# Where the block sums of a source are formed, and side loads in pieces

### What does this kernel compute?

```python
def _swiglu(x, w_gate, w_up, w_down):
    return (jax.nn.silu(x @ w_gate) * (x @ w_up)) @ w_down

# first_block, per layer
x = x + 0.5 * _swiglu(_rms_norm(x, norm_ffn1[l]), ...)
h = _rms_norm(x, norm_mix[l])
proj = (h @ w_in[l]).astype(jnp.float32)
...
x = x + mix @ w_out[l]
x = x + 0.5 * _swiglu(_rms_norm(x, norm_ffn2[l]), ...)

# second_block, per layer
x = x + mixer(h, ...)              # ends in @ w_out
x = x + conv_ffn(rmsnorm(x, g_ffn[l]), w_up[l], conv_w[l], conv_b[l], w_down[l])

def conv_ffn(h, w_up, conv_w, conv_b, w_down):
    ...
    a = sum(a_pad[:, j:j + T] * conv_w[j] for j in range(CONV_WIDTH_2)) + conv_b
    return (jax.nn.silu(a) * b) @ w_down
```

### Which lines change?

The sums of the source's blocks are no longer formed in the residual tiles. The scaled tiles are kept in a buffer of eight tiles (`fresh`, where the weights' block sums lie later), the residual tiles go in natural order, and in places 0 and 1 of the gated product, both straight, VectorE forms two chunks of sums each, every chunk in a buffer of its own. The pair in blocks at place 1 becomes straight in every gated product that opens a feed-forward network (3, 5, 7, 9 are left). The masks are loaded in four pieces, the large weights of the last mixer in two each, one piece or two at a time between weight tiles from place 3 on, where before all were issued at place 5.

```diff
-FIRST_BLOCKED, EARLY_BLOCKED, LATE_BLOCKED = (3, 5, 7, 9), (1, 3, 5, 7, 9), (0, 2, 4, 6, 8, 10)
+EARLY_BLOCKED, LATE_BLOCKED = (3, 5, 7, 9), (0, 2, 4, 6, 8, 10)
...
-        return self.masks[:, :], self.dram["masks"]
+        edges = [NCB * k // 4 for k in range(5)]
+        return [(self.masks[:, a:b], self.dram["masks"][:, a:b]) for a, b in zip(edges, edges[1:])]
...
-                    if i == 5 and p.beside:
-                        sp.wait_ge(rstd_ready, p.rstds)
-                        for to, src in p.beside:
+                    for k, (to, src) in enumerate(p.beside):
+                        if i == 3 + 6 * k // len(p.beside):
+                            if k == 0:
+                                sp.wait_ge(rstd_ready, p.rstds)
                             sp.dma_start(to, src).then_inc(beside_loaded, 16)
-                        total_beside += len(p.beside)
+                            total_beside += 1
...
-                        for k, c in enumerate(PAIRED):
+                        for c in range(KD):
...
+                    if i == p.blocked[0]:
+                        pe.wait_ge(own["turn_ready"], p.turns + KD // 2)
...
                     if p.kind == "gated":
-                        if source == "x" and u < 2:
-                            for j in (2 * u, 2 * u + 1):
-                                self.open_turn(dve, own, j)
+                        if p.normed and i < 2:
+                            self.make_turns(dve, own, p, i)
                         split_sums_lo(u + 1, 0)
                         split_sums_lo(u + 1, 1)
                         self.scale_straight(dve, own, u, p, i)
...
+        if p.normed and i == p.blocked[0]:
+            dve.wait_ge(own["turned"], p.turns + KD // 2)
...
+    def turns_hi(self, act, own, p, i):
+
+        for j in (2 * i, 2 * i + 1):
+            act.wait_ge(own["turned"], p.turns + j + 1)
+            self.nc.scalar.activation(self.turn_hi[:, j, :], self.turn_raw[:, j, :], ACT.Copy).then_inc(own["turn_hi_ready"], 1)
+
+    def make_turns(self, dve, own, p, i):
 
         v, step = self.nc.vector, own["turn_step"]
         half = lambda at, k: at[:, k * HALF:(k + 1) * HALF]
+        dve.wait_ge(own["next_ready"], p.fresh + KD)
+        for j in (2 * i, 2 * i + 1):
+            early, late, raw, n = self.fresh[:, j, :], self.fresh[:, KD // 2 + j, :], self.turn_raw[:, j, :], p.turns + j
+            v.tensor_tensor(half(raw, 3), half(early, 1), half(early, 0), ALU.subtract).then_inc(step, 1)
+            v.tensor_tensor(half(raw, 1), half(late, 1), half(early, 1), ALU.subtract)
+            dve.wait_ge(step, 2 * n + 1)
+            v.tensor_tensor(half(raw, 0), half(late, 1), half(raw, 3), ALU.subtract).then_inc(step, 1)
+            dve.wait_ge(step, 2 * n + 2)
+            v.tensor_tensor(half(raw, 2), half(late, 0), half(raw, 0), ALU.subtract).then_inc(own["turned"], 1)
+        for j in (2 * i, 2 * i + 1):
+            dve.wait_ge(own["turn_hi_ready"], p.turns + j + 1)
+            v.tensor_tensor(self.turn_lo[:, j, :], self.turn_raw[:, j, :], self.turn_hi[:, j, :].bitcast(F32), ALU.subtract).then_inc(own["turn_ready"], 1)
...
             v.tensor_tensor(self.src_lo[:, i, :], fresh, self.src_hi[:, i, :].bitcast(F32), ALU.subtract).then_inc(own["src_ready"], 1)
-            if p.paired_next() and i % 2:
-                self.turn_chunk(dve, own, self.temps[:, 4, :], fresh, self.turns_raw, i // 2, p.turns + i // 2, between)
-            else:
-                between()
-        else:
-            between()
+        between()
```

More of the change, by code:

```diff
@@ L41 @@
 DECAYED_AT = (7, 12)
-PAIRED = [0, 4, 1, 5, 2, 6, 3, 7]
 HALF = T // 2
@@ L163, in paired_next @@
         return self.kind == "residual" and self.next_gain is not None and self.next.kind == "gated"
-    def tile(self, i):
-        return PAIRED[i] if self.kind == "residual" and self.next_gain is not None and self.paired_next() else i
     def in_blocks(self, i):
@@ L176, in makes_beside, with feed_forward @@
         return tuple(range(2 * (i - first), 2 * (i - first) + 2)) if first <= i < first + KD // 2 else ()
-FIRST_BLOCKED, EARLY_BLOCKED, LATE_BLOCKED = (3, 5, 7, 9), (1, 3, 5, 7, 9), (0, 2, 4, 6, 8, 10)
-def feed_forward(up, down, layer, factor, next_gain, taps=None, tap_bias=None, opens=False):
+EARLY_BLOCKED, LATE_BLOCKED = (3, 5, 7, 9), (0, 2, 4, 6, 8, 10)
+def feed_forward(up, down, layer, factor, next_gain, taps=None, tap_bias=None):
     half = KF // 2
@@ L186, in feed_forward @@
     for part in range(2):
-        blocked = LATE_BLOCKED if part else FIRST_BLOCKED if opens else EARLY_BLOCKED
+        blocked = LATE_BLOCKED if part else EARLY_BLOCKED
         out.append(Product("gated", (up, layer * KF + part * half, KD), half, "x", same_norm=part == 1, blocked=blocked, offset=part * half, taps=taps, tap_bias=tap_bias))
@@ L243, in __init__ @@
         self.temps = temps[:, 0:8 * T].rearrange("p (n t) -> p n t", t=T)
-        self.turns_raw = temps[:, 0:4 * HALF]
         self.gate_room = temps[:, 6 * T:6 * T + 2 * (T + 2)].rearrange("p (s t) -> p s t", s=2)
@@ L259, in __init__ @@
         self.hid_lo = at("hid_lo", [P, KF // 2, T], self.AT_HID + KF // 2 * T, F32R)
-        self.open_turns = at("open_turns", [P, 4 * HALF], self.AT_HID + (KF // 2 - 2) * T)
-        self.open_fresh = at("open_fresh", [P, KD, T], self.AT_HID + (KF - KD) * T)
+        self.turn_raw = at("turn_raw", [P, KD // 2, 4 * HALF], self.AT_TURN + 4 * (KD // 2) * HALF)
+        self.fresh = at("fresh", [P, KD, T], self.AT_SUM_HI)
         self.arena = at("arena", [P, 34 * T], self.AT_WORK)
@@ L371, in chain @@
             p.turns = turns - KD // 2 if p.kind == "gated" else turns
+            p.fresh = fed - KD
             p.normed = p.kind != "residual" and not p.same_norm
-            p.after_turns = p.kind == "gated" and p.normed and k > 0
             rstds += p.normed
@@ L428, in _ @@
                         n = self.SLOT if p.kind == "gated" else kc * P
-                        sp.dma_start(self.tile_raw[:, u % R, 0:n], self.weight_part(name, at, p.stride * p.tile(i))).then_inc(landed[u % R], 16)
+                        sp.dma_start(self.tile_raw[:, u % R, 0:n], self.weight_part(name, at, p.stride * i)).then_inc(landed[u % R], 16)
                     if u == R - 1:
@@ L482, in straight_pair @@
                     for bank, blocks in ((gate_bank, (0, 1)), (up_bank, (3, 2))):
-                        for k, c in enumerate(PAIRED):
+                        for c in range(KD):
                             if i == 0 and blocks[0] == 0:
-                                pe.wait_ge(src_ready, p.src + k + 1)
+                                pe.wait_ge(src_ready, p.src + c + 1)
                             wh = one(self.tile_hi[:, u % 2, :], blocks[c // 4], c % 4)
                             wl = one(self.tile_lo[:, u % R, :], blocks[c // 4], c % 4)
-                            nc.tensor.matmul(bank, wh, self.src_hi[:, c, :], start=(k == 0), stop=False)
+                            nc.tensor.matmul(bank, wh, self.src_hi[:, c, :], start=(c == 0), stop=False)
                             nc.tensor.matmul(bank, wh, self.src_lo[:, c, :], start=False, stop=False)
-                            mm = nc.tensor.matmul(bank, wl, self.src_hi[:, c, :], start=False, stop=(k == KD - 1))
+                            mm = nc.tensor.matmul(bank, wl, self.src_hi[:, c, :], start=False, stop=(c == KD - 1))
                         mm.then_inc(multiplied if blocks[0] == 0 else unit_done, 1)
@@ L503, in pair, with product @@
                     turn = lambda j, k: (half(self.turn_hi[:, j, :], k), half(self.turn_lo[:, j, :], k))
-                    first_blocked = lambda p: p.blocked[0]
-                    def product(bank, weights, block, by, start, of=None, turned=False):
+                    def product(bank, weights, block, by, start):
                         for j in range(KD // 2):
-                            if i == first_blocked(p):
-                                if turned:
-                                    pe.wait_ge(own["turn_ready"], p.turns + j + 1)
-                                else:
-                                    pe.wait_ge(src_ready, p.src + 2 * j + 1 + of)
                             (wh, wl), (hi, lo) = weights(block, j), by(j)
@@ L518, in product @@
                         return mm
+                    if i == p.blocked[0]:
+                        pe.wait_ge(own["turn_ready"], p.turns + KD // 2)
                     pe.wait_ge(sum_split, 2 * s + 1)
-                    product(carried, combined, 0, lambda j: turn(j, 3), True, turned=True).then_inc(multiplied, 1)
+                    product(carried, combined, 0, lambda j: turn(j, 3), True).then_inc(multiplied, 1)
                     pe.wait_ge(tile_split, u + 1)
-                    product(first_bank, straight, 0, lambda j: source(j, 0), True, of=0).then_inc(multiplied, 1)
```

(84 more changed lines are left out.)

### What does the profiler show before the change?

How to read it: one execution, slowest core, us unless ns; L and a number is a source line. 1 busy time by engine, 2 the same in 40 slices (tenths; PEclk the granted TensorE clock), 3 DMA queues, 4 the chain that set the end, 5 groups by cost and what they waited for, 6 DMA issues and landing times. The chain is left out here.

```text
span 3487.7 us, 55877 instructions
## 1 busy us (share of the span) xinstructions
PE 3320.8 (95%) x23506; PEld 2819.6 (81%) x23506; DVE 2188.5 (63%) x3286; ACT 1475.5 (42%) x2153; POOL 333.9 (10%) x277
## 2 busy tenths in 40 slices
PE   6999999989999999999989999988999997989998
PEld 5889879779897989878768898876888875669896
DVE  5556565666566656555576466556858664778585
ACT  4334356644244424355744243434424332644242
POOL 0000325400000000042600000010000001400000
PEclk9999999999999999999999999999999999999999
DMA  2232320022322232220022322312222241022322
GB/s 105 93 106 94 111 79 10 26 88 95 105 94 94 94 107 93 89 102 33 15 73 97 103 97 85 132 50 85 93 95 99 88 155 46 14 85 94 106 93 83
DMA packets 54682, 296.89 MB, mean 85 GB/s; under 512 B 6048, under 2 KB 6944, under 8 KB 36384
## 3 DMA queue, kind: packets, MB, share of 16 engines
q1 hardware_dynamic: 54432, 293.31, 24.9%
HBM read 291.19 MB, written 2.10 MB: 84 GB/s over the span
## 5 line engine op out<-in xcount | busy, mean ns | idle before, releaser
L556 ACT ACTIVATE tile_hi<-raw_tiles 128x1024 fp32r<-128x1024 f32 (+3 forms) x354 | 488.9, 1381 | 521.2 <-PE bank L473 424.0
L622 DVE TENSOR_TENSOR tile_lo<-raw_tiles,tile_hi 128x1024 fp32r<-128x1024 f32 (+3 forms) x354 | 582.2, 1645 | 147.1 <-ACT tile_hi L556 138.2
L471 PE MATMUL bank<-hid_hi,tile_hi 128*128 128x512 f32 x1312 | 519.0, 396 | 41.1 <-DVE tile_lo L622 40.9
L472 PE MATMUL bank<-hid_lo,tile_hi 128*128 128x512 f32 x1312 | 516.4, 394 | 0.0
L473 PE MATMUL bank<-hid_hi,tile_lo 128*128 128x512 f32 x1312 | 515.9, 393 | 0.0
L488 PE MATMUL bank<-src_hi,tile_hi 128*128 128x512 f32 x1072 | 422.7, 394 | 9.1 <-DVE tile_lo L622 7.6
L489 PE MATMUL bank<-src_lo,tile_hi 128*128 128x512 f32 x1072 | 419.1, 391 | 0.0
L490 PE MATMUL bank<-src_hi,tile_lo 128*128 128x512 f32 x1072 | 418.3, 390 | 0.0
L471 PEld LDWEIGHTS bank<-hid_hi,tile_hi 128*128 128x128 f32 x1312 | 249.7, 190 | 102.4 <-issue 46.8
L473 PEld LDWEIGHTS bank<-hid_hi,tile_lo 128*128 128x128 f32 x1312 | 249.9, 190 | 52.9
L472 PEld LDWEIGHTS bank<-hid_lo,tile_hi 128*128 128x128 f32 x1312 | 250.2, 191 | 51.6
(11 more groups left out here) (401 smaller groups left out, 6626.9 us busy)
## 6 DMA issues: line engine op xcount, KB each, us to landing
raw_tiles<-in_gu SPq DMA_DIRECT2D x132, 1024.0 KB, 4.9
raw_tiles<-in_down SPq DMA_DIRECT2D x96, 704.0 KB, 4.1
raw_tiles<-in_w_in SPq DMA_DIRECT2D x46, 512.0 KB, 3.6
raw_tiles<-in_a_in SPq DMA_DIRECT2D x17, 512.0 KB, 3.6
raw_tiles<-in_w_out SPq DMA_DIRECT2D x16, 512.0 KB, 3.6
raw_tiles<-in_w_mem SPq DMA_DIRECT2D x16, 512.0 KB, 3.6
masks<-in_masks SPq DMA_DIRECT2D x4, 1948.0 KB, 8.1
raw_tiles<-in_b_in SPq DMA_DIRECT2D x9, 512.0 KB, 3.7
```

The lines of the kernel that those rows point to most:

```text
L471: nc.tensor.matmul(bank, wh, hi[:, c, 0:p.n], start=(c == 0), stop=False)
L472: nc.tensor.matmul(bank, wh, lo[:, c, 0:p.n], start=False, stop=False)
L556: nc.scalar.activation(self.tile_hi[:, u % 2, 0:width(u)], self.tile_raw[:, u % R, 0:width(u)], ACT.Copy).then_inc(hi_ready, 1)
L622: v.tensor_tensor(self.tile_lo[:, u % R, 0:width(u)], self.tile_raw[:, u % R, 0:width(u)], self.tile_hi[:, u % 2, 0:width(u)].bitcast(F32) ...
```

### What were the times without the change?

| what | value |
|---|---|
| time, median of 3 | 3487.24 us (3480.0 to 3488.65) |
| profiled execution, time / span | 3489.51 us / 3487.7 us |
| TensorE busy | 3320.8 us, 95% |
| VectorE busy | 2188.5 us, 63% |
| ScalarE busy | 1475.5 us, 42% |
| mean granted clock | 0.98 |

### What was predicted before the run?

The prediction took TensorE as the bound, except in five residual stages where VectorE's block sums hold it up. Its terms, -38 - 20 - 4 + 6 - 6 = -62 us, gave 3425 us, between 3402 and 3452.

### Did it help?

Faster: a run takes 2.3% less time than it did.

The kernel after takes 3404.65 us (median of 4 runs, 3404.01 to 3405.73) against 3486.09 us before on the same chips: ratio 0.9769, 95% interval 0.9752 to 0.9786, 81 us less. The profiled execution of after has a span of 3403.4 us and a mean granted clock of 0.991.

The account below looks back on a forecast made before the run.

Parts of the forecast that it names:

- The main cause: Five residual stages: VectorE's block sums stand ahead of the next weight tile's split, so TensorE waits 41.1 us.
- The waits and the clock: Residual stages: about 38 of 41.1 us waits go; low clock in four w_out-like stages, 5 us each, 20 in all.
- The loads in pieces: Last mixer's projection: loads no longer lumped ahead of weight tiles; 6 of the 7.3 us before src_hi matmuls go.
- The pair at place 1 made straight: Five opening gated stages: 512-column matmuls cost at most 1.3 us more each, 6 over five; ScalarE copy wait saves 4.
- the assumed bound: Straight pair replacing blocks: 48 matmuls of 512 columns for 84 of 256, at most 1.3 us more per stage.
- VectorE late in the tapped stages: Gated stages: VectorE late for first pair in blocks, 53 us of moved work on path, 3505 us; slower chance 0.03.

### Why was the prediction right, and what its sum missed?

**The main cause.** VectorE formed the source's block sums after every second tile of five residual stages, and the split of the next weight tile stood behind them in program order. In the kernel before, the split followed the sums' last subtraction, which started at 706.01 us, and ended just before TensorE's wait of 2.92 us did:

```profile
707.15 0.68 DVE L1066 TENSOR_TENSOR temps<-temps 128x512 f32<-128x512 f32 x1
707.75 1.22 DVE L622 TENSOR_TENSOR tile_lo<-raw_tiles,tile_hi 128x1024 fp32r<-128x1024 f32 x1
...
709.12 0.76 PE L471 MATMUL bank<-hid_hi,tile_hi 128*128 128x512 f32 x1 [2.92 <-DVE tile_lo L622]
```

TensorE sat idle 41.1 us in all before those matmuls, and 0.2 us after the change. With block places and loads changed and the sums left in the residual tiles, the kernel took 3466.5 us and kept 41.0 us of idle time; moving the sums took it to 3404.65 us. So the sums are worth 62 of the 81 us. The order of the tiles and the buffers moved with them, and no run separates these three. From the kernel before to the kernel after, the four output projections fell from 59.1, 54.6, 57.5 and 55.9 us to 43.5 us each (53.1 us) and the down projection from 66.5 to 59.6 us, 60.0 us in all. From the kernel that kept the sums they fell by 55.9 us; the other 4 us are low-clock stretches that fell differently there, behind the same waits.

**The waits and the clock (forecast -38 and -20, measured -60.0 together).** Right, and the split holds as well. Three gaps of 2.9 us in each output projection make 4 x 8.7 = 35 us, the down projection's waits 6.0 us. Behind such gaps matmuls started 0.43 us apart in place of 0.23, at half the granted clock, one of its two levels (1.2 instead of 2.4 GHz). The trace of before has 34 us at the half level in these four stages. Some 2 us of them lie inside gaps, where TensorE does nothing; the other 32 cost 16 us. A kernel that only put unused matmuls into those gaps took 3471.0 us against 3486.0, and its four stages took 52.8 us each at full clock: 15.9 us less in the stages, 15 in the whole. The Trainium skill, in TensorE: Matmul & The Clock Gate, section Terms, puts the penalty at the throttled time times one minus the ratio; by that rule 34 us at half clock are an estimate of 17 us, and the 15.9 us that the filled stages gave back come close. The Trainium skill, on the same page in the section "What's actually happening", says that "the default state is throttled, and activity releases the throttle", and the filled gaps bear that out.

**The loads in pieces (forecast -6, measured -9.7).** The mechanism was right, the term too small. The last mixer's projection fell from 58.5 to 48.8 us. The 7.3 us wait was the stated part; half clock behind it was left out: 4.5 us at the half level after the wait, which cost 2.3 us. The stretches of before show both (behind the 10 us: busy us and count of TensorE, of its weight loads, of VectorE, ScalarE and GpSimd, then the clock, the DMA engines' share and GB/s):

```profile
2868.00:2878.00 10.00, 10.00 (x46) 8.27 (x45) 6.93 (x8) 1.06 (x1) 0.00 (x0) 1.00 1.03 433
2878.00:2888.00 10.00, 3.77 (x17) 2.80 (x15) 1.46 (x3) 1.21 (x2) 0.00 (x0) 0.94 0.91 372
2888.00:2898.00 10.00, 8.97 (x30) 7.24 (x31) 3.30 (x4) 1.94 (x2) 0.00 (x0) 0.72 0.00 1
```

and those of after show the loads spread out:

```profile
2798.00:2808.00 10.00, 10.00 (x46) 8.29 (x45) 6.41 (x7) 2.12 (x2) 0.00 (x0) 1.00 1.01 413
2808.00:2818.00 10.00, 10.00 (x46) 8.29 (x45) 6.92 (x8) 2.12 (x2) 0.00 (x0) 1.00 0.65 207
2818.00:2828.00 10.00, 10.00 (x46) 8.29 (x45) 4.88 (x6) 1.83 (x2) 0.00 (x0) 1.00 0.70 248
```

Before, the side loads held the queues at 433 and 372 GB/s while a weight tile stood behind them (ScalarE waited up to 14.5 us for one, 4.6 us after), TensorE did 3.77 us of work in 10, and the clock then stood at 0.72. The same bytes in pieces let each weight tile through. In the kernel with the sums in their old place and the loads in pieces this stage took 48.9 us.

**The pair at place 1 made straight (forecast +6 for the columns and -4 for the wait).** This step failed: the net +2 us had the wrong sign. With block places and loads changed and the sums still in the residual tiles, the five gated stages that lost a block pair went from 119.9, 120.8, 119.5, 124.1 and 123.0 us to 119.2, 121.5, 118.8, 119.9 and 119.5 us, 8.4 us less. The straight pair costs less than the assumed bound. A tile stage without waits has 264 matmuls in 59.6 us, 0.226 us each, so a straight pair takes 48 x 0.226 = 10.8 us (the prediction's 10.4 came from 46 matmuls in a stretch of 10 us, a count that takes in those that reach over its edges); the second half of a network, five straight pairs and six in blocks in 114.9 us, leaves (114.9 - 54.2) / 6 = 10.1 us for a pair in blocks. The difference is 0.7 us, 3.6 over five, not 6. And all of the 8.1 us wait for ScalarE's copy went, not half of it: two of its four instances were 2.9 us long and stood in the stages with the convolution's taps, where 4.2 and 3.5 us were gained. Behind one of them the clock had been at half for 3.4 us, another 1.7 us that the sum left out.

**VectorE late in the tapped stages (named as the way to a slower kernel, at +53 us).** It happens, at less than a sixth of that size. With the sums moved, the two tapped stages rose from 119.9 and 119.5 to 123.8 us each: TensorE waits 2.9 us in each for the low part of the weights' sums, since two pairs' worth of moved sums and the taps stand ahead of it on VectorE, and a low-clock stretch of 3.4 us follows. Together that is 8 us. Putting the first pair in blocks one place later there brought them to 122.1 and 121.0 us and the kernel to 3398.7 us; 4.5 of these 6 us lie in the two stages.

**What the sum left out.** The first gated stage of the run was taken as unchanged, since it already formed its sums in its first two pairs. It fell from 128.3 to 123.2 us, and stayed at 128.8 us as long as the sums kept their one shared scratch buffer. Before, VectorE waited 1.13 us for ScalarE after each of four chunks; TensorE then stood still for 4.8 us before the first pair in blocks, and the clock was at half for 6.8 us, 4.0 of them behind the wait. After, VectorE formed two chunks and then took the low part of both, was 5 us earlier at the weights' sums (67.1 in place of 72.2 us), and TensorE no longer waited there. The buffer per chunk, which lets it do so, is the likely reason; it was not tried by itself. The five opening stages behind these residual tiles also lost their wait of 1.2 to 2.4 us before the matmul that sums the squares, 8.6 us before in all; with the sums kept in the residual tiles 8.1 us of it stayed. Between chains, the mixers' stages took 6 us less in the profiled execution of after, and no run shows that to be the change's: one of them, with the same code, took 66.4, 64.9, 66.6, 60.5 and 61.9 us in the five kernels' profiled executions, as its low-clock stretches fell.

**A wait that came with the change.** After each output projection, the first gated matmul now starts 1.2 us late, 4.8 us in four places (before, one such wait of 0.7 us). The profile names no releaser for it, but the timeline of after does: the split of the gated product's first weight tile, twice as large as those of the output projection (2.29 us and not 1.23), ends at 2361.50 us, 0.1 us before TensorE starts, and so in all four places.

```profile
2359.21 2.29 DVE L613 TENSOR_TENSOR tile_lo<-raw_tiles,tile_hi 128x2048 fp32r<-128x2048 f32 x1 [1.03 <-ACT tile_hi L548]
...
2361.61 0.47 PE L485 MATMUL bank<-src_hi,tile_hi 128*128 128x512 f32 x1 [1.23 <-issue]
```

The account of the two spans, 84 us: residual stages 60.0, last projection 9.7, first gated stage 5.1, other opening gated stages 7.8, mixers 6, less the 4.8 us of that wait. Against it the forecast of 62 us left out or had too small 10 us in the opening gated stages, 5 in the first gated stage, 4 in the loads, 2 in the residual stages and the mixers' 6, and did not have the 4.8 us that were lost. That the measured time still lies in the range of 3402 to 3452 us, 3 us above its lower end, is in part luck: without the 8 us by which VectorE came late it would have been about 3397 us, and the kernel with the first pair later there, at 3398.7 us, is outside.

### What carries over to other kernels?

On an engine that takes its work in program order, ask of each piece what stands behind it: work that only a later stage needs should not come ahead of the operand that the next tile waits for, even if the engine is busy 63% on average. Price each gap of TensorE with its wait and with the half clock that may follow it (here 16 us behind 35 us of gaps), everywhere in the kernel and for both sides of the sum. And after moving work, look for the stage where the receiving engine was already fullest; here that was the one with the taps.

### What did the runs show of the hardware that was not expected?

- Unused work made the kernel faster: 144 extra matmuls in twelve gaps of 2.9 us took 15 us off (3486.0 to 3471.0 us; 8 to 17 by the 95% interval).
- Not each gap costs the same. Gaps of 2.0 us in the down projection (6.0 us in three) had no low-clock stretch behind them in the profiled execution of before; in that with the gaps of the output projections filled there was one of 3.4 us, and the stage took 68.1 us instead of 66.5. The three gaps of up to 2.9 us in each output projection of before were followed by three, one, two and two low-clock stretches, 13.6, 3.4, 10.2 and 6.8 us long together. With 8.7 us of waits in each, that is why the four stages took 59.1, 54.6, 57.5 and 55.9 us. With the same twelve gaps and other block places and loads, the stretches were 6.8, 3.4, 10.2 and 3.4 us long together.
- At full clock a matmul of 512 columns starts every 0.226 us here, and every 0.43 us at half clock. The Trainium skill, in TensorE: Matmul & The Clock Gate, section "Wait — 56ns, not 53.3ns?", has 215.7 ns and 426.7 ns between the starts of back-to-back matmuls. The half-clock figure agrees; at full clock the trace of this kernel's split operands shows about 10 ns more, and for this kernel the trace decides.
